# A decoder layer on one Trainium2 core: the scores of an NSA head for two key sets made together, their second parts in the two row halves of TensorE's array

## The chip, the cores and the metric

The kernel runs on one core of a Trainium2 chip. The metric is the device time of one execution in microseconds; three executions give a median.

## What is computed

One decoder layer on x (1, 256, 2048) in float32: a SwiGLU block, token mixing with two groups of heads, a second SwiGLU block, a last RMSNorm; each block has shifts, scales and gates computed from the vector c. Only the token mixing bears on the change:

- 8 MLA heads: queries and keys of 192 (128 plus 64 with rotary position), values of 128, causal softmax.
- 8 NSA heads in two groups of 4, queries and keys of 192, values of 128. Each head attends over three key sets of its group and adds the three results with gates: compressed keys (15 blocks), selected keys, window keys. With 256 positions all blocks are selected and the window covers all, so the last two are plain causal attentions with a position bias over two different key sets:

```
s_c = einsum(qi, kc)    * scale + bias     # 15 compressed keys
s_s = einsum(qi, k_sel) * scale + bias_s   # key set 1
s_w = einsum(qi, kw)    * scale + bias     # key set 2
o = gi[..., 0:1] * o_c + gi[..., 1:2] * o_s + gi[..., 2:3] * o_w
```

A score is a dot product over 192 numbers. The array contracts over at most 128 rows, so it is made as two matmuls that add into PSUM: a first part over numbers 0 to 127 and a second part over numbers 128 to 191.

## The kernel before

The program lays out every engine's queue by hand; semaphores order the engines against each other. The stages follow each other: ada projections and the first SwiGLU (gu0, dn0), the input projection (`win`), with the compression of keys and values beside it, the small projections `uq` and `ukv`, the attention, the output projection (`wout`), the second SwiGLU (gu1, dn1). In the weight stages each weight is split in two parts (ScalarE makes w_hi at L1457, VectorE w_lo at L1885) and each product is three matmuls (L810 to L812).

The compression (L1168) multiplies 32-column weights into four strips of 32 output partitions, one `l` each.

Score sets u = 0 to 15 belong to NSA heads (u // 2 is the head; u even uses key set 1 and also the compressed keys, u odd key set 2), u = 16 to 23 to MLA heads. The keys lie transposed in `kT128` (rows: numbers 0 to 127) and `kT64` (rows 0 to 63: numbers 128 to 191, rows 64 to 127: zeros, set once by GpSimd). `qkT[:, b]` holds a head's transposed queries: columns 0 to 255 the first part, columns 256 to 511 the second. `turn_q` makes it with four transposes a head; rows 64 to 127 of the second part hold the next numbers of `proj`, which the zeros of `kT64` cancel. So the second matmul runs over 128 rows. All are fp32, and the trace shows each fp32 matmul as two MATMUL instructions of the same form; a transpose is one.

The attention is a software pipeline over steps s = 0 to 26. Each engine goes through the steps in its own queue:

- TensorE in step s: `turn_q(s)` (for NSA only where s is even), `score(s-1)`, `turn_p(s-2)` (three transposes of the probabilities, L1346), `times_v(s-3)` (six instructions, L1363).
- ScalarE: `copy_q(s)` (L1791, out of PSUM into qkT), `exps(s-1)` (L1797), `copy_p(s-2)` (L1804), and in steps 10 to 13 one w_hi slot of `wout`.
- VectorE: `copy_qr(s)` (L2436, MLA only), `maxima(s-1)` (L2448: scores plus bias out of PSUM, with their maximum; after even NSA sets a copy of the compressed scores, L2454), `outputs(s-3)` (L2463 to L2474), and in steps 10 to 13 one w_lo slot. In step 16 it first makes the compressed logits (L2483, L2488).

Scores of even u lie in PSUM bank 2, of odd u in bank 3. The waits around the score: it needs the head's copied q (`qk_copied`), and its bank free, that is the maxima of u-2 (`maxed`) and, for even u, the compressed scores of the head before (`cmp_taken`). `turn_q(17)` waits for `qr_copied` of the first MLA head. For each row tile t of 128 queries, L1333 makes the first part and L1336 the second, over 128 or 256 keys (144 and 272 with the compressed ones).

Of the kernel before, what the change touches and what calls it, by code (L numbers as in the profile page):

```python
# [23 lines left out]
P = 128  # L24
# [6 lines left out]
D, SEQ, FF = 2048, 256, 5632  # L31
TT = SEQ // P
# [4 lines left out]
HEADS = 8  # L37
# [34 lines left out]
CMP_COLS = 16  # L72
# [189 lines left out]
def decoder_layer(nc, x, c, w_ada, b_ada, norm_ffn1, w1_gate, w1_up, w1_down, norm_mix, w_in,  # L262
# [21 lines left out]
    with ExitStack() as ctx:  # L284
# [105 lines left out]
        def has_cmp(u):  # L390

            return u < 2 * HEADS and u % 2 == 0

        def key_start(kx):

            return kx * SEQ + CMP_COLS * min(max(kx - 1, 0), GROUPS)

        def key_pair(T, r):

            at = key_start(2 * r) - CMP_COLS * (r == 1)  # L400
            step = SEQ + CMP_COLS * (r == 1)
            return T[:, at:at + 2 * step].rearrange("p (k n) -> p k n", k=2)[:, :, step - SEQ:step]

        def cmp_keys(T):

            return T[:, 2 * SEQ:4 * SEQ + GROUPS * CMP_COLS].rearrange("p (g n) -> p g n", g=GROUPS)[:, :, 0:CMP_COLS]

        def key_columns(u, t):

            return t * P + (t + 1) * CMP_COLS * has_cmp(u), (t + 1) * P  # L410
# [331 lines left out]
        def _(pool):  # L742
# [27 lines left out]
                    .then_inc(nrm[n]["T_lo_done"], 1)  # L770

            pool.wait_ge(mm_done, Unit("dn0", D // CW - 1).done(KF // 2 - 1))
            pool.memset(kT64[ROPE:P], 0.0).then_inc(A["pads_set"], 1)
            pool.wait_ge(A["pads_set"], 1)
            pool.memset(cmp_keys(kT128)[:, :, N_CMP:CMP_COLS], 0.0).then_inc(A["pads_set"], 1)
            pool.wait_ge(A["pads_set"], 2)
            pool.memset(cmp_keys(kT64)[0:ROPE, :, N_CMP:CMP_COLS], 0.0).then_inc(A["pads_set"], 1)
            pool.wait_ge(A["pads_set"], 3)
            for i, blocks in enumerate((kpe128, vpe, kpe64)):
                pool.memset(blocks[:, :, GROUPS * N_CMP:32], 0.0).then_inc(A["cmp_pads_set"], 1)  # L780
                pool.wait_ge(A["cmp_pads_set"], i + 1)
# [1 line left out]
                round_lo("mla", r, cqT, 2 * r)  # L783
            pool.wait_ge(mm_done, Unit("win", STAGES["win"][0] - 1).done(KD // 2 - 1))
            pool.memset(krT[0:ROPE], 0.0).then_inc(A["pads_set"], 1)
            pool.wait_ge(A["pads_set"], 4)

            for r in (3, 4):
                round_lo("mla", r, ckvT, 2 * r - 6)
# [18 lines left out]
        def _(pe):  # L808
# [373 lines left out]
            def turn_keys(r):  # L1182
                k0 = C_NK + 2 * r * DK
                pe.wait_ge(copied["win"], win_copied((k0, k0 + 2 * DK)))
                for i in range(2):
                    for t in range(TT):
                        k0 = C_NK + (2 * r + i) * DK
                        cols = slice(i * SEQ + t * P, i * SEQ + (t + 1) * P)
                        pe.transpose(ps[:, T_BANK, cols], proj[:, t, k0:k0 + P], ident[:, :])
                        mm = pe.transpose(ps[0:ROPE, T_BANK + 1, cols], proj[:, t, k0 + P:k0 + DK], ident[:, :])  # L1190
                mm.then_inc(A["k_turned"], 1)

            def turn_mla(r):
# [52 lines left out]
            def turn_rope_keys():  # L1246

                pe.wait_ge(copied["win"], 2 * STAGES["win"][0])
                pe.wait_ge(pool_step, 6 * TT)
                pe.wait_ge(A["hidT_copied"], 1)  # L1250
                pe.wait_ge(A["kc_copied"], 2)
                pe.wait_ge(A["pads_set"], 4)
                pe.wait_ge(nrm["mla"]["tmp_done"], 5)
                for t in range(TT):
                    mm = pe.transpose(ps[:, T_BANK + 1, t * P:(t + 1) * P], proj[:, t, C_KR - ROPE:C_KR + ROPE], ident[:, :])
                mm.then_inc(A["kr_turned"], 1)

            def turn_q(u):
                nsa = u < NSA
                if nsa and u % 2:  # L1260
                    return
                h = u // 2 if nsa else u - NSA
                e = h if nsa else HEADS + h
                if e > 0:
                    pe.wait_ge(A["qk_copied"], e)
                if e == HEADS:
                    pe.wait_ge(A["kr_copied"], 1)
                    pe.wait_ge(pool_step, 18 * TT)
                elif e > HEADS:
                    pe.wait_ge(A["qr_copied"], h)  # L1270
                for t in range(TT):
                    cols = slice(t * P, (t + 1) * P)
                    cols2 = slice(SEQ + t * P, SEQ + (t + 1) * P)
                    if nsa:
                        q0 = C_NQ + h * DK
                        pe.transpose(ps[:, T_BANK, cols], proj[:, t, q0:q0 + NOPE], ident[:, :])
                        mm = pe.transpose(ps[:, T_BANK, cols2], proj[:, t, q0 + NOPE:q0 + NOPE + P], ident[:, :])
                    else:
                        pe.transpose(ps[:, T_BANK, cols], q_mla[:, t, h * DK:h * DK + NOPE], ident[:, :])
                        pe.transpose(ps[:, T_BANK, cols2], kv_mla[:, t, h * 2 * P:h * 2 * P + P], ident[:, :])  # L1280
                        mm = pe.transpose(ps[:, T_BANK + 1, cols], q_mla[:, t, (h + 1) * DK - P:(h + 1) * DK], ident[:, :])
                mm.then_inc(A["q_turned"], 1)
# [28 lines left out]
            pe.wait_ge(A["vc_copied"], 2 * HPG)  # L1311


            def score(u):
                nsa = u < NSA
                h = u // 2 if nsa else u - NSA
                e = h if nsa else HEADS + h
                b = e % 2
                pe.wait_ge(A["qk_copied"], e + 1)
                if not nsa:  # L1320
                    pe.wait_ge(A["qr_copied"], h + 1)
                if u >= 2:
                    pe.wait_ge(A["maxed"], 2 * (u - 1))
                else:
                    pe.wait_ge(copied["ukv"], 2 * (STAGES["ukv"][0] - 1))
                if u >= 2 and u % 2 == 0:
                    pe.wait_ge(A["cmp_taken"], min(u // 2, HEADS))
                kx = (1 + u % 2) * GROUPS + h // HPG
                for t in range(TT):
                    c0, w = key_columns(u, t)  # L1330
                    dst = ps[:, 2 + u % 2, c0 - CMP_COLS if has_cmp(u) else c0:c0 + w]
                    keys = slice(key_start(kx) - CMP_COLS * has_cmp(u), key_start(kx) + w)
                    pe.matmul(dst, qkT[:, b, t * P:(t + 1) * P],  # L1333
                              kT128[:, keys] if nsa else qkT[:, b, SEQ:SEQ + w], start=True, stop=False)
                    q_rope = qkT[:, b, SEQ + t * P:SEQ + (t + 1) * P] if nsa else qrT[:, b, t * P:(t + 1) * P]
                    mm = pe.matmul(dst, q_rope, kT64[:, keys] if nsa else krT[:, 0:w], start=False, stop=True)  # L1336
                mm.then_inc(A["scored"], 1)

            def turn_p(u):
# [531 lines left out]
        def _(dve):  # L1871
# [450 lines left out]
            fresh_unit(Unit("win", 0), "mix", 4, 20, 1, Unit("dn0", LAST_CW), gate_b)  # L2322
            def copy_rope_keys(r):
                dve.wait_ge(A["k_turned"], r + 1)
                dve.tensor_copy(key_pair(kT64, r)[0:ROPE],
                                ps[0:ROPE, T_BANK + 1, :].rearrange("p (k n) -> p k n", k=2))\
                   .then_inc(A["kT64_copied"], 1)

            def copy_positions():
# [304 lines left out]
```

## Time and profile before

| | |
|---|---|
| Time, three runs | 2053.89 us median (2053.76 to 2054.78) |
| Profiled execution, first to last instruction | 2052.7 us |
| TensorE busy | 2019.7 us (98%), 9299 matmul instructions |
| VectorE busy | 1393.5 us (68%) |
| ScalarE busy | 876.4 us (43%) |
| GpSimd busy | 36.6 us (2%) |
| Chain that ended last | TensorE 94% |
| Of it L810, L811, L812 | 29% each |
| Attention, NSA part | from 1123 to 1168 us |

The busy time of TensorE counts from a matmul's start to its modelled end, and matmuls overlap, so the time that one holds the array is read from the distance between starts. "PE" is TensorE's matmuls, "PEld" its weight loads, DVE VectorE, ACT ScalarE, POOL GpSimd. In a timeline consecutive instructions of a kind stand in one row with their count.

### The profile page before, as it was taken

The numbers are of one execution on the slowest core, as the hardware profiler recorded it, in microseconds if no ns is written. First come the engines' busy times: TensorE is split into PE (matmuls) and PEld (weight loads), VectorE is DVE, ScalarE is ACT, GpSimd is POOL, SyncE is SP. The second block draws the span as 40 slices with busy tenths as digits, with TensorE's granted clock in tenths as the row PEclk, the third lists the DMA queues.
The fourth block names the chain that finished last, engine by engine and source line by source line (L and its number), as shares of the span: only waits on it lengthen the run. The fifth ranks groups of instructions, "written<-read, shape, count | busy, mean of one in ns | idle before, by whom it ended". The sixth has DMA issues, their size and how long they took to land.

```text
span 2052.7 us, 26825 instructions
## 1 busy us (share of the span) xinstructions
PE 2019.7 (98%) x9299; PEld 1602.7 (78%) x9299; DVE 1393.5 (68%) x1852; ACT 876.4 (43%) x1127; POOL 36.6 (2%) x56
## 2 busy tenths in 40 slices
PE   7999999999999999999999999999999999999998
PEld 4668888788888888787787878788888888888886
DVE  3557878877778888996556669777774455445454
ACT  4334344344443333543445644544444444434343
POOL 0000000000000000000005000000000000000000
PEclk8999999999999999999999999999999999999999
DMA  9988988899899889798966148599986677676654
GB/s 359 386 314 308 355 318 297 282 299 279 275 320 327 309 308 343 234 367 282 295 195 240 42 147 303 165 281 291 294 249 195 193 206 203 194 217 199 199 185 134
DMA packets 341269, 533.10 MB, mean 260 GB/s; under 512 B 80825, under 2 KB 95252, under 8 KB 340280
## 3 DMA queue, kind: packets, MB, share of 16 engines
q1 hardware_dynamic: 340280, 527.81, 77.8%
q10 hardware_dynamic: 896, 4.06, 0.5%
q8 instruction: 57, 0.93, 0.2%
q14 instruction: 36, 0.29, 0.0%
HBM read 520.04 MB, written 3.89 MB: 255 GB/s over the span
## 4 chain that ended last, share of the span: by engine, by line
PE 94%; DVE 2%; issue 1%; ACT 1%; DMA 1%; ACTq 0%; SPq 0%
PE ps L810 29%; PE ps L812 29%; PE ps L811 29%; PE ps L854 2%; PE ps L839 1%; PE ps L872 1%; DVE ada_acc L1903 1%; PE ps L1333 1%; PE ps L1336 1%; PE ps L1363 1%; DVE w_lo L1885 1%; PE ps L1168 0%; PE ps L1058 0%; ACT w_hi L1457 0%; DMA raw<-in_w_uq_dram 0%
## 5 line engine op out<-in xcount | busy, mean ns | idle before, releaser
L1457 ACT ACTIVATE w_hi<-raw 128x1024 fp32r<-128x1024 f32 (+1 forms) x657 | 689.1, 1054 | 931.5 <-PE ps L812 554.7
L1885 DVE TENSOR_TENSOR w_lo<-raw,w_hi 128x1024 fp32r<-128x1024 f32 (+1 forms) x657 | 796.4, 1220 | 402.4 <-ACT w_hi L1457 398.3
L810 PE MATMUL ps<-w_hi,hT_hi 128*128 128x512 f32 (+1 forms) x1856 | 742.0, 400 | 7.2 <-DVE hT_lo L2020 4.3
L812 PE MATMUL ps<-w_hi,hT_lo 128*128 128x512 f32 (+1 forms) x1856 | 732.1, 394 | 0.0
L811 PE MATMUL ps<-w_lo,hT_hi 128*128 128x512 f32 (+1 forms) x1856 | 732.0, 394 | 0.0
L810 PEld LDWEIGHTS ps<-w_hi,hT_hi 128*128 128x128 f32 x1856 | 350.0, 189 | 102.1 <-issue 14.2
L812 PEld LDWEIGHTS ps<-w_hi,hT_lo 128*128 128x128 f32 x1856 | 350.1, 189 | 83.8
L811 PEld LDWEIGHTS ps<-w_lo,hT_hi 128*128 128x128 f32 x1856 | 350.4, 189 | 80.0 <-issue 0.5
L1903 DVE SCALAR_TENSOR_TENSOR ada_acc<-ada_raw,silu_c,ada_acc 128x512 f32<-128x512 f32 x420 | 315.6, 751 | 8.1
L810 PE MATMUL ps<-w_hi,actT_hi 128*128 128x512 f32 x704 | 280.0, 398 | 0.0
L812 PE MATMUL ps<-w_hi,actT_lo 128*128 128x512 f32 x704 | 279.1, 396 | 0.0
L811 PE MATMUL ps<-w_lo,actT_hi 128*128 128x512 f32 x704 | 279.1, 396 | 0.0
L812 PEld LDWEIGHTS ps<-w_hi,actT_lo 128*128 128x128 f32 x704 | 132.6, 188 | 32.3
L810 PEld LDWEIGHTS ps<-w_hi,actT_hi 128*128 128x128 f32 x704 | 132.6, 188 | 32.1
L811 PEld LDWEIGHTS ps<-w_lo,actT_hi 128*128 128x128 f32 x704 | 132.6, 188 | 31.8
L1922 DVE TENSOR_REDUCE mod_cols<-ps 128x4 f32<-128x512 f32 (+1 forms) x36 | 24.8, 690 | 75.8 <-PE ps L839 75.8
L2046 DVE TENSOR_TENSOR silu_gate<-silu_gate,ps 128x512 f32<-128x512 f32 x42 | 27.0, 684 | 45.4 <-PE ps L812 45.4
L1463 ACT ACTIVATE silu_gate<-ps 128x512 f32<-128x512 f32 x42 | 22.8, 596 | 34.6 <-PE ps L812 34.6
L854 PE MATMUL ps<-ada_half,silu_pad 128*32 128x512 f32 x256 | 32.8, 653 | 0.7 <-ACT silu_pad L1610 0.7
L1797 ACT ACTIVATE probs<-probs,neg_max 128x128 f32<-128x128 f32 (+1 forms) x48 | 21.4, 447 | 23.3 <-DVE neg_max L2448 23.2
L1590 ACT ACTIVATE proj<-ps 128x512 f32<-128x512 f32 (+1 forms) x20 | 11.5, 573 | 33.3 <-PE ps L812 33.3
L2448 DVE CUSTOM_DVE_ANT_0 probs<-ps,bias_toeplitz 128x128 f32<-128x128 f32 (+1 forms) x48 | 15.2, 354 | 13.8 <-PE ps L1336 13.8
(235 smaller groups left out, 929.7 us busy)
## 6 DMA issues: line engine op xcount, KB each, us to landing
ada_raw<-in_w_ada_dram SPq DMA_DIRECT2D x224, 512.0 KB, 5.6
raw<-in_w_gate_dram SPq DMA_DIRECT2D x176, 512.0 KB, 4.8
raw<-in_w_up_dram SPq DMA_DIRECT2D x176, 512.0 KB, 5.0
raw<-in_w_down_dram SPq DMA_DIRECT2D x176, 512.0 KB, 4.8
raw<-in_w_in_dram SPq DMA_DIRECT2D x72, 512.0 KB, 5.8
ada_half<-in_w_ada_dram SPq DMA_DIRECT2D x16, 2048.0 KB, 12.7
raw<-in_w_out_dram SPq DMA_DIRECT2D x32, 512.0 KB, 5.0
actT_lo<-norm_tmp SPq DMA_DIRECT2D x240, 32.0 KB, 3.2
```

Source lines behind the costliest of these rows:

```text
L810: pe.matmul(bank, lhs_hi, rhs_hi, start=start, stop=False)
L811: pe.matmul(bank, lhs_hi, rhs_lo, start=False, stop=False)
L812: return pe.matmul(bank, lhs_lo, rhs_hi, start=False, stop=stop)
L839: mm = pe.transpose(ps[:, ADA_BANK, b * P:(b + 1) * P], acc[:, a, b * P:(b + 1) * P], ident[:, :])
L854: mm = pe.matmul(ps[32 * g:32 * g + 32, ROW_BANK[q % 2], :], silu_pad[:, k, :], ada_half[:, i % HALF_RING, kk * CW:(kk + 1) * CW], start=k ...
L1457: act.activation(part(U, w_hi, s), part(U, raw, s), ACT.Copy).then_inc(hi_done, 1)
L1463: act.activation(act_sg[:, t, :], ps[:, t, :], ACT.Silu).then_inc(gu[f]["silu_done"], 1)
L1797: act.activation(probs[:, u % 2, sl], probs[:, u % 2, sl], ACT.Exp, bias=neg_max[:, u, t:t + 1], scale=-1.0, accum_out=row_sum[:, u, t:t + ...
L1885: dve.tensor_tensor(part(U, w_lo, s), part(U, raw, s), part(U, w_hi, s).bitcast(F32), ALU.subtract)\
L1903: dve.scalar_tensor_tensor(acc[:, a, :], ada_raw[:, slot, kk * CW:(kk + 1) * CW], silu_c[:, k:k + 1], b_row[:, a, :] if k == 0 else acc[:, ...
L1922: dve.tensor_reduce(mod_cols[:, bass.ds(col * 4, 4)], ps[:, ADA_BANK, :].rearrange("p (b n) -> p b n", b=4), AX.X, ALU.add)\
L2046: dve.tensor_tensor(act_sg[:, t, :], act_sg[:, t, :], ps[:, 2 + t, :], ALU.mult)\
```

## The change

- `turn_keys(2)` (key set 2 of both groups) turns 128 numbers instead of 64, so that numbers 128 to 191 of these keys arrive in rows 64 to 127; `copy_rope_keys(2)` copies them from those rows of PSUM into rows 64 to 127 of `kT64`, at the columns where key set 1 has its own in rows 0 to 63.
- The zeros of `kT64` are no longer set; one memset less on GpSimd, and counts of `pads_set` are lower by one.
- `turn_q` makes six transposes a head instead of four: the second part of the query is put into rows 64 to 127 (a 128-wide transpose that begins 64 numbers earlier) and then over rows 0 to 63.
- `score_pair(h)` makes sets 2h and 2h+1 together, in the step of 2h; in the step of 2h+1 nothing is left to do. The four first parts come first, then the four second parts: key set 1 over rows 0 to 63 into bank 2, key set 2 over rows 64 to 127 into bank 3, alternating. Both `scored` counts are given by the last two matmuls.
- The pair needs both banks, so it waits for the maxima of 2h-1 and the compressed scores of head h-1.
- For MLA heads the scores are as before.

```diff
--- before.py
+++ after.py
@@ -770,12 +770,10 @@
                     .then_inc(nrm[n]["T_lo_done"], 1)
 
             pool.wait_ge(mm_done, Unit("dn0", D // CW - 1).done(KF // 2 - 1))
-            pool.memset(kT64[ROPE:P], 0.0).then_inc(A["pads_set"], 1)
+            pool.memset(cmp_keys(kT128)[:, :, N_CMP:CMP_COLS], 0.0).then_inc(A["pads_set"], 1)
             pool.wait_ge(A["pads_set"], 1)
-            pool.memset(cmp_keys(kT128)[:, :, N_CMP:CMP_COLS], 0.0).then_inc(A["pads_set"], 1)
+            pool.memset(cmp_keys(kT64)[0:ROPE, :, N_CMP:CMP_COLS], 0.0).then_inc(A["pads_set"], 1)
             pool.wait_ge(A["pads_set"], 2)
-            pool.memset(cmp_keys(kT64)[0:ROPE, :, N_CMP:CMP_COLS], 0.0).then_inc(A["pads_set"], 1)
-            pool.wait_ge(A["pads_set"], 3)
             for i, blocks in enumerate((kpe128, vpe, kpe64)):
                 pool.memset(blocks[:, :, GROUPS * N_CMP:32], 0.0).then_inc(A["cmp_pads_set"], 1)
                 pool.wait_ge(A["cmp_pads_set"], i + 1)
@@ -783,7 +781,7 @@
                 round_lo("mla", r, cqT, 2 * r)
             pool.wait_ge(mm_done, Unit("win", STAGES["win"][0] - 1).done(KD // 2 - 1))
             pool.memset(krT[0:ROPE], 0.0).then_inc(A["pads_set"], 1)
-            pool.wait_ge(A["pads_set"], 4)
+            pool.wait_ge(A["pads_set"], 3)
 
             for r in (3, 4):
                 round_lo("mla", r, ckvT, 2 * r - 6)
@@ -1187,7 +1185,10 @@
                         k0 = C_NK + (2 * r + i) * DK
                         cols = slice(i * SEQ + t * P, i * SEQ + (t + 1) * P)
                         pe.transpose(ps[:, T_BANK, cols], proj[:, t, k0:k0 + P], ident[:, :])
-                        mm = pe.transpose(ps[0:ROPE, T_BANK + 1, cols], proj[:, t, k0 + P:k0 + DK], ident[:, :])
+                        if r < 2:
+                            mm = pe.transpose(ps[0:ROPE, T_BANK + 1, cols], proj[:, t, k0 + P:k0 + DK], ident[:, :])
+                        else:
+                            mm = pe.transpose(ps[:, T_BANK + 1, cols], proj[:, t, k0 + P - ROPE:k0 + DK], ident[:, :])
                 mm.then_inc(A["k_turned"], 1)
 
             def turn_mla(r):
@@ -1249,7 +1250,7 @@
                 pe.wait_ge(pool_step, 6 * TT)
                 pe.wait_ge(A["hidT_copied"], 1)
                 pe.wait_ge(A["kc_copied"], 2)
-                pe.wait_ge(A["pads_set"], 4)
+                pe.wait_ge(A["pads_set"], 3)
                 pe.wait_ge(nrm["mla"]["tmp_done"], 5)
                 for t in range(TT):
                     mm = pe.transpose(ps[:, T_BANK + 1, t * P:(t + 1) * P], proj[:, t, C_KR - ROPE:C_KR + ROPE], ident[:, :])
@@ -1274,7 +1275,9 @@
                     if nsa:
                         q0 = C_NQ + h * DK
                         pe.transpose(ps[:, T_BANK, cols], proj[:, t, q0:q0 + NOPE], ident[:, :])
-                        mm = pe.transpose(ps[:, T_BANK, cols2], proj[:, t, q0 + NOPE:q0 + NOPE + P], ident[:, :])
+                        r0 = q0 + NOPE - ROPE
+                        pe.transpose(ps[:, T_BANK, cols2], proj[:, t, r0:r0 + P], ident[:, :])
+                        mm = pe.transpose(ps[0:ROPE, T_BANK, cols2], proj[:, t, q0 + NOPE:q0 + DK], ident[:, :])
                     else:
                         pe.transpose(ps[:, T_BANK, cols], q_mla[:, t, h * DK:h * DK + NOPE], ident[:, :])
                         pe.transpose(ps[:, T_BANK, cols2], kv_mla[:, t, h * 2 * P:h * 2 * P + P], ident[:, :])
@@ -1311,29 +1314,51 @@
             pe.wait_ge(A["vc_copied"], 2 * HPG)
 
 
-            def score(u):
-                nsa = u < NSA
-                h = u // 2 if nsa else u - NSA
-                e = h if nsa else HEADS + h
-                b = e % 2
-                pe.wait_ge(A["qk_copied"], e + 1)
-                if not nsa:
-                    pe.wait_ge(A["qr_copied"], h + 1)
-                if u >= 2:
-                    pe.wait_ge(A["maxed"], 2 * (u - 1))
+            def score_pair(h):
+
+                u, b, g = 2 * h, h % 2, h // HPG
+                pe.wait_ge(A["qk_copied"], h + 1)
+                if h > 0:
+                    pe.wait_ge(A["maxed"], 2 * u)
+                    pe.wait_ge(A["cmp_taken"], h)
                 else:
                     pe.wait_ge(copied["ukv"], 2 * (STAGES["ukv"][0] - 1))
-                if u >= 2 and u % 2 == 0:
-                    pe.wait_ge(A["cmp_taken"], min(u // 2, HEADS))
-                kx = (1 + u % 2) * GROUPS + h // HPG
+
+                def at(v, t):
+                    c0, w = key_columns(v, t)
+                    pad = CMP_COLS * has_cmp(v)
+                    return ps[:, 2 + v % 2, c0 - pad:c0 + w], pad, w
+
+                for t in range(TT):
+                    for v in (u, u + 1):
+                        dst, pad, w = at(v, t)
+                        k0 = key_start((1 + v % 2) * GROUPS + g)
+                        pe.matmul(dst, qkT[:, b, t * P:(t + 1) * P], kT128[:, k0 - pad:k0 + w], start=t == 0, stop=False)
+                for t in range(TT):
+                    for v in (u, u + 1):
+                        dst, pad, w = at(v, t)
+                        rows, k0 = slice(v % 2 * ROPE, (v % 2 + 1) * ROPE), key_start(GROUPS + g)
+                        mm = pe.matmul(dst, qkT[rows, b, SEQ + t * P:SEQ + (t + 1) * P], kT64[rows, k0 - pad:k0 + w],
+                                       start=False, stop=t == TT - 1)
+                        if t == TT - 1:
+                            mm.then_inc(A["scored"], 1)
+
+            def score(u):
+                if u < NSA:
+                    if u % 2 == 0:
+                        score_pair(u // 2)
+                    return
+                h, b = u - NSA, u % 2
+                pe.wait_ge(A["qk_copied"], HEADS + h + 1)
+                pe.wait_ge(A["qr_copied"], h + 1)
+                pe.wait_ge(A["maxed"], 2 * (u - 1))
+                if u % 2 == 0:
+                    pe.wait_ge(A["cmp_taken"], HEADS)
                 for t in range(TT):
                     c0, w = key_columns(u, t)
-                    dst = ps[:, 2 + u % 2, c0 - CMP_COLS if has_cmp(u) else c0:c0 + w]
-                    keys = slice(key_start(kx) - CMP_COLS * has_cmp(u), key_start(kx) + w)
-                    pe.matmul(dst, qkT[:, b, t * P:(t + 1) * P],
-                              kT128[:, keys] if nsa else qkT[:, b, SEQ:SEQ + w], start=True, stop=False)
-                    q_rope = qkT[:, b, SEQ + t * P:SEQ + (t + 1) * P] if nsa else qrT[:, b, t * P:(t + 1) * P]
-                    mm = pe.matmul(dst, q_rope, kT64[:, keys] if nsa else krT[:, 0:w], start=False, stop=True)
+                    dst = ps[:, 2 + u % 2, c0:c0 + w]
+                    pe.matmul(dst, qkT[:, b, t * P:(t + 1) * P], qkT[:, b, SEQ:SEQ + w], start=True, stop=False)
+                    mm = pe.matmul(dst, qrT[:, b, t * P:(t + 1) * P], krT[:, 0:w], start=False, stop=True)
                 mm.then_inc(A["scored"], 1)
 
             def turn_p(u):
@@ -2322,8 +2347,9 @@
             fresh_unit(Unit("win", 0), "mix", 4, 20, 1, Unit("dn0", LAST_CW), gate_b)
             def copy_rope_keys(r):
                 dve.wait_ge(A["k_turned"], r + 1)
-                dve.tensor_copy(key_pair(kT64, r)[0:ROPE],
-                                ps[0:ROPE, T_BANK + 1, :].rearrange("p (k n) -> p k n", k=2))\
+                rows = slice(0, ROPE) if r < 2 else slice(ROPE, P)
+                dve.tensor_copy(key_pair(kT64, min(r, 1))[rows],
+                                ps[rows, T_BANK + 1, :].rearrange("p (k n) -> p k n", k=2))\
                    .then_inc(A["kT64_copied"], 1)
 
             def copy_positions():
```

## Rows read from the trace of the kernel before

**Rows 1.** Busy time of a stretch: TensorE, weight loads, VectorE, ScalarE, GpSimd; granted clock.
```profile
1123.00:1142.00 19.00, 19.00 (x139) 17.52 (x138) 10.44 (x58) 12.36 (x41) 0.00 (x0) 1.00 0.00 1
```

**Rows 2.** Timeline, one NSA head: start us, us (merged rows overlap), what, idle before it.
```profile
1131.87 0.41 PE L1333 MATMUL ps<-kT,qkT 128*128 128x144 f32 x2
...
1132.12 0.41 PE L1336 MATMUL ps<-kT,qkT 128*128 128x144 f32 x2
...
1132.37 0.62 PE L1333 MATMUL ps<-kT,qkT 128*128 128x272 f32 x2
...
1132.82 0.62 PE L1336 MATMUL ps<-kT,qkT 128*128 128x272 f32 x2
...
1133.28 0.49 PE L1346 MATMUL ps<-ident,probs 128*128 128x128 f32 x3
1133.48 0.29 DVE L2448 CUSTOM_DVE_ANT_0 probs<-ps,bias_toeplitz 128x128 f32<-128x128 f32 x1 [0.74 <-PE ps L1336]
...
1134.05 0.08 DVE L2448 DVE_READ_ACCUMULATOR2_ANT neg_max<- 128x1 f32 x1
...
1134.28 0.27 PE L1276 MATMUL ps<-ident,proj 128*128 128x128 f32 x1
...
1134.55 0.61 DVE L2474 TENSOR_SCALAR proj<-ps,coef 128x128 f32<-128x128 f32 x2
...
1134.94 0.39 PE L1336 MATMUL ps<-kT,qkT 128*128 128x128 f32 x2
...
1135.16 0.60 PE L1333 MATMUL ps<-kT,qkT 128*128 128x256 f32 x2
...
1135.60 0.59 PE L1336 MATMUL ps<-kT,qkT 128*128 128x256 f32 x2
...
1136.03 0.49 PE L1346 MATMUL ps<-ident,probs 128*128 128x128 f32 x3
...
1137.03 0.29 PE L1333 MATMUL ps<-kT,qkT 128*128 128x144 f32 x1
```

**Rows 3.** Timeline of TensorE around one round of the compression.
```profile
943.72 0.40 PE L811 MATMUL ps<-w_lo,hT_hi 128*128 128x512 f32 x1
943.95 0.39 PE L812 MATMUL ps<-w_hi,hT_lo 128*128 128x512 f32 x1
944.27 1.07 PE L1168 MATMUL ps<-q_mla,kpe 128*32 128x256 f32 x16
945.27 0.50 PE L810 MATMUL ps<-w_hi,hT_hi 128*128 128x512 f32 x1
945.61 0.40 PE L811 MATMUL ps<-w_lo,hT_hi 128*128 128x512 f32 x1
```

**Rows 4.** Timeline of TensorE where transposes follow 32-row matmuls.
```profile
914.29 0.33 PE L1189 MATMUL ps<-ident,proj 128*128 128x128 f32 x1
914.46 0.27 PE L1190 MATMUL ps<-ident,proj 128*64 128x128 f32 x1
914.57 0.27 PE L1189 MATMUL ps<-ident,proj 128*128 128x128 f32 x1
```

**Rows 5.** Timeline, start of the attention: head 1's q copy, score 2.
```profile
1125.99 0.57 ACT L1791 ACTIVATE qkT<-ps 128x512 f32<-128x512 f32 x1
...
1126.64 0.49 PE L1333 MATMUL ps<-kT,qkT 128*128 128x144 f32 x2
```

**Rows 6.** Timeline of VectorE: the first maxima of sets 10 and 13.
```profile
1150.36 0.28 DVE L2448 CUSTOM_DVE_ANT_0 probs<-ps,bias_toeplitz 128x128 f32<-128x128 f32 x1
...
1161.77 0.28 DVE L2448 CUSTOM_DVE_ANT_0 probs<-ps,bias_toeplitz 128x128 f32<-128x128 f32 x1
```

**Rows 7.** Timeline: outputs of 12, first MLA q copy, score 16.
```profile
1164.56 0.61 DVE L2474 TENSOR_SCALAR proj<-ps,coef 128x128 f32<-128x128 f32 x2 [0.31 <-PE ps L1363]
...
1166.19 0.42 DVE L2436 COPY qrT<-ps 128x256 f32<-128x256 f32 x1
...
1167.90 0.39 PE L1333 MATMUL ps<-qkT 128*128 128x128 f32 x2
```

## The prediction

> **What bounds the kernel now.** I read the page first: TensorE is busy nearly all the time and nearly all of that is weight stages, which the change leaves alone. What it touches lies in the 45 us of the NSA heads' attention, from 1123 to 1168 us. The busy-time table of a stretch there [rows 1] has TensorE busy for 19.00 of 19.00 us at a granted clock of 1.00, which is the 2.4 GHz level, VectorE for 10.44 and ScalarE for 12.36. So until 1147 us the stage goes at TensorE's pace, and I read starts in the timeline, not durations (matmuls overlap). From 1147 to 1162 us it doesn't: in steps 10 to 13 ScalarE and VectorE also make a slot of w_hi and w_lo for `wout`, and three steps of that take 1161.77 - 1150.36 = 11.41 us, 3.80 each [rows 6], a ring of maxima, exponent, copy, w_hi, w_lo on those two engines. Then TensorE leads again. I call the maxima of score set u M(u).
>
> One head in the TensorE part [rows 2]: from the first score of one head to that of the next, 1137.03 - 1131.87 = 5.16 us. Each fp32 matmul is two instructions. The second parts (L1336) hold 0.25 (1132.12 to 1132.37), 0.46 (1132.82 to 1133.28), 0.22 (1134.94 to 1135.16) and 0.43 (1135.60 to 1136.03): 1.36 us a head. The first parts have the same forms, so 1.36 too.
>
> **The change, part by part.**
>
> *Second parts in two row halves.* u = 2h takes rows 0 to 63 (0.25 + 0.46 = 0.71 us), 2h+1 takes rows 64 to 127 (0.22 + 0.43 = 0.65). Side by side the longer counts: 0.71 for 1.36, 0.65 us saved. No row halves run here before; the nearest thing is the compression's L1168, whose four column strips are separate tiles too [rows 3]: 16 instructions of 256 columns between 944.27 and 945.27, where 16 of such a form in a row would hold 16 x 0.215 = 3.44 us. They run four abreast, with fp32 operands. Bounds: 0 to 0.65 saved; I take 0.65.
>
> The Trainium skill (TensorE: Matmul & The Clock Gate, Part 3, "Measured speedup vs the span model") has four row tiles at 3.07 times one, not 4. No row here shows row tiles; the column tiles lie nearer to 4. An estimate with that page's efficiency makes two halves 1.53 times as fast, 0.89 us instead of 0.71, and the sum below some 1 us longer.
>
> *Entering and leaving the halves.* L1168 starts 0.32 after the last full-width matmul (943.95 to 944.27), where the distance is 0.23 (943.72 to 943.95): 0.09 [rows 3]. Behind it the first full-width one again starts late and its follower comes 0.34 later instead of 0.23 (945.27 to 945.61), as its weights weren't loaded ahead: 0.11 more. In: 0.09 + 0.11 = 0.20, as the half tiles load 128 columns too. Out to transposes: those sixteen lasted 1.00 (944.27 to 945.27), four rounds of 0.215 are 0.86, and of the 0.14 over I put 0.09 to leaving, as on the way in; and for the load of ident or probs 0.17 - 0.11 = 0.06 (914.29, 914.46, 914.57) [rows 4]: 0.15. Together 0.35 a head; bounds 0 (overlapped) and 0.40.
>
> *Transposes.* `turn_q` makes two more per head at 0.11 each [rows 4]: +0.22. Head 0's lie in the last ukv unit, which is TensorE's pace: +0.22 on the path. The wider transposes in `turn_keys(2)`, the copy from rows 64 to 127 and one memset less on GpSimd cost or give nothing: L1189 with 128 columns and L1190 with 64 both hold 0.11 [rows 4], VectorE's copy has as many columns as before, and GpSimd has nothing to do there that anyone waits for. Were the copy late, it would cost its own length, some 0.57 by ScalarE's of 512 columns [rows 5].
>
> *Work per head:* 5.16 - 0.65 + 0.22 + 0.35 = 5.08 us, 0.08 less. Now the new order and its waits.
>
> *Start.* M(0) needed 1.41 us of scores (1131.87 to 1133.28 is the same form); now it needs the pair: 1.36 + 0.20 + 0.71 = 2.27, +0.86. That passes on: M(0), exponent, and only behind it in ScalarE's queue the copy of head 1's q. That copy ends at 1125.99 + 0.57 = 1126.56 and score 2 starts at 1126.64 [rows 5]. So head 1 starts 0.86 late; TensorE has nothing else to do, since score(1) is already made.
>
> *Steady heads.* `score_pair(h)` waits for M(2h-1), not M(2h-2), and its own M(2h+1) stands in VectorE's queue behind the outputs of 2h-2, which wait for `times_v`. From the pair's start: 2.27 + 0.15, then turn_p and times_v 1.00 (1133.28 to 1134.28), = 3.42; outputs start 0.27 behind (1134.28 to 1134.55), at 3.69, and hold 0.61; VectorE starts the next a little before their end, so M(2h+1) starts at about 4.25. A set of maxima takes 0.65 (1133.48 to 1134.05 + 0.08), a wake-up 0.06: next pair at 4.96. TensorE is ready at 5.08. So the wait fits, by 0.12 us. Behind that wait are queued turn_p, times_v and all of TensorE. Heads 1 to 3: 3 x -0.08 = -0.24.
>
> *Entry to the slow ring.* It starts at M(9), before 1136.23 - 1131.87 = 4.36 after its head's start (scores end at 1136.03, plus the 0.20 from 1133.28 to 1133.48), now 4.25: -0.11. Inside the ring a pair starts 0.71 behind M(2h-1) and its scores land 2.27 + 0.20 later, 3.18 in all, against 3.80 to the next maxima [rows 6]: hidden, with 0.62 to spare. Late by here: 0.86 - 0.24 - 0.11 = 0.51, and 0.22 for head 0's transposes: 0.73.
>
> *Exit.* Before, score 16 (the first MLA head) starts 1167.90 - 1161.77 = 6.13 behind M(13) [rows 6, 7]. Score 14 had run while the ring turned; pair 7 can't, it waits for M(13). Now from M(13): 0.71, pair 2.42, turn_p and times_v 1.00, wake-up 0.27 = 4.40 to the outputs of 12. Before, those started at 1164.56, and 2.05 later (1166.19 + 0.42) VectorE had copied the first MLA q, behind the memset and compressed logits. `turn_q(17)` waits for that copy: 4.40 + 2.05 + 0.06, and six transposes of 0.11: 7.17. +1.04.
>
> *Sum:* 0.73 + 1.04 = +1.77 us. The profiled execution, span 2052.7, would become 2054.5; the median of the runs lies 1.2 above that span, so 2053.9 + 1.8 = 2055.7. MLA heads and everything behind are TensorE-bound and unchanged, so nothing gives it back.
>
> **Rivals.**
> 1. *The halves don't run side by side.* Then every pair is 0.65 longer, which counts at the start, in three heads, at M(9) and at the exit: 6 x 0.65 = 3.9, 2055.7 + 3.9 = 2059.6, and slower than noise. The place is L1336's successor; it decides when less than 40% of the overlap comes (1.77 + 6 x 0.39 = 4.1). Against it: the column strips [rows 3]. For it: both halves of the array write through the same columns, which no row here shows.
> 2. *Half the overlap.* The two instructions of each fp32 matmul follow each other on one half, and starts stay in program order, so only neighbours overlap: 0.25/2 + 0.25/2 + 0.46/2 + 0.46/2 + 0.43/2 = 0.92 instead of 0.71. 6 x 0.21 = 1.3: 2057.0. Against: the sixteen of L1168 took 1.00 us [rows 3], where such an order would need nine rounds of 0.215, 1.9. The Trainium skill (the same page and part, "The mechanism") has matmuls start and end strictly in program order; between the two instructions of one fp32 matmul the strips don't bear that out.
> 3. *The switches are free.* -0.35 at the same six places, -2.1: 2053.6. For it: a full queue could hide the load. Against: both switches are visible in rows 3 and 4.
> 4. *Faster by more than noise.* All overlap and no switch save 8 x (0.65 - 0.22) = 3.4 us, less than 0.2% of 2054 even with no new wait.
>
> **How the numbers follow.** 0.2%, about what a measurement can tell from no change, is 4.1 us. Forecast 0.60 (2054.7 to 2056.6), rival 2 0.18, rival 3 0.09, rival 1 0.12, anything else 0.01. The range takes in rivals 3 and 2 and the runs' own scatter, and leaves rival 1 out: 2053.5 to 2057.9. Faster 0.01, same 0.87, slower 0.12.
>
> **What would show it.** Second parts of u and u+1 start within some hundredths of each other and their block holds 0.7 us; L1346 or L1363 follows 0.15 late; a head's period is 5.1; TensorE waits for ScalarE's qkT copy before head 1, for M(odd) hardly at all before head 4, and for VectorE's qrT copy before score 16; score 16 starts near 1169.7. A block of 1.3 us is rival 1, of 0.9 rival 2. Wrong altogether if the stages behind 1190 us move: I found no reason.

## The result, and the profile after

| | before | after |
|---|---|---|
| Time, median of 21 runs each | 2054.78 us | 2057.83 us |
| Ratio after to before | | 1.0016, 95% interval 1.0010 to 1.0022 |
| Profiled execution, first to last instruction | 2052.7 us | 2054.4 us |
| First NSA score to first MLA score | 44.75 us | 47.72 us |

The kernel got slower, by 3.05 us between the medians and by 3.3 us by the ratio (2.1 to 4.5 by its interval): less than 0.2%, but more than the 1.8 us forecast. The spans of the two profiles don't show it rightly: the first matmul over `actT` starts at 576.9 us before and 575.5 after, in a part that the change doesn't touch. There the granted clock differs between the two executions (it stays at 1.00 from 35.9 us on before, from 28.3 us on after), which I take for the reason. I therefore compare one stretch, from the first NSA score to the first MLA score. From there to the start of the last matmul it lasts the same, 874.70 us before and 874.72 after.

The lines of the changed kernel answer so: L1336 makes the first parts, L1341 the second parts, L1277, L1279 and L1280 the six transposes, L1371 turns p, L1388 multiplies v, L2474 is the maxima, L2462 the first MLA q copy, L1822 the exponent, L1816 the q copy, L1482 and L1910 w_hi and w_lo.

One head of the TensorE-bound part, timeline of TensorE (start us, us, what); it answers to [rows 2]:

```profile
1131.33 1.52 PE L1336 MATMUL ps<-kT,qkT 128*128 128x144 f32 x8
1132.78 0.97 PE L1341 MATMUL ps<-kT,qkT 64*128 64x144 f32 x8
1133.68 0.55 PE L1371 MATMUL ps<-ident,probs 128*128 128x128 f32 x3
1134.06 0.83 PE L1388 MATMUL ps<-proj,probsT 128*128 128x128 f32 x6
1134.73 0.27 PE L1277 MATMUL ps<-ident,proj 128*128 128x128 f32 x1
1134.84 0.27 PE L1279 MATMUL ps<-ident,proj 128*128 128x128 f32 x1
...
1136.39 0.41 PE L1336 MATMUL ps<-kT,qkT 128*128 128x144 f32 x2
```

Eight second-part instructions hold 0.90 us (1132.78 to 1133.68), switches included, where they held 1.36 us without any; the next head comes after 5.06 us instead of 5.16. The forecast was 5.08. The slow part is not. Busy time of stretches (TensorE, weight loads, VectorE, ScalarE, GpSimd; then the granted clock), and the timeline of TensorE:

```profile
1123.00:1142.00 19.00, 18.39 (x144) 14.99 (x143) 9.94 (x60) 11.83 (x42) 0.00 (x0) 1.00 0.00 1
1151.00:1154.00 3.00, 1.31 (x9) 1.05 (x9) 1.98 (x6) 1.98 (x4) 0.00 (x0) 1.00 0.49 167
1154.00:1159.00 5.00, 4.78 (x22) 3.33 (x23) 2.80 (x12) 2.39 (x7) 0.00 (x0) 0.66 0.39 125
```

```profile
1151.04 0.55 PE L1371 MATMUL ps<-ident,probs 128*128 128x128 f32 x3 [0.31 <-ACT probs L1822]
1151.42 0.93 PE L1388 MATMUL ps<-proj,probsT 128*128 128x128 f32 x6
1154.22 2.57 PE L1336 MATMUL ps<-kT,qkT 128*128 128x144 f32 x8 [1.87 <-issue]
1156.72 1.63 PE L1341 MATMUL ps<-kT,qkT 64*128 64x144 f32 x8
1158.29 0.55 PE L1371 MATMUL ps<-ident,probs 128*128 128x128 f32 x3
...
1162.95 1.60 PE L1336 MATMUL ps<-kT,qkT 128*128 128x144 f32 x8 [1.79 <-issue]
1164.47 0.97 PE L1341 MATMUL ps<-kT,qkT 64*128 64x144 f32 x8
```

TensorE is idle for 1.87 us ahead of pair 6, after a stretch in which it worked only in bits. Then the granted clock drops: 0.66 is a mean of 1.00 and of 0.5, the level of 1.2 GHz, which the trace's clock record holds for 3.4 us from 1154.7, 0.5 us behind the end of the idle time. Pair 6 lasts 4.06 us to the next instruction, pair 7 at full clock 2.42. In the kernel before the clock was 1.00 from 36 to 2046 us.

### The profile page after: what moved, and what is told of

The parts are those of the page before. It is cut to its first block, busy times and chain, and to the rows that moved or that the text cites. A ratio compares the mean times of both kernels' runs of the same rounds, so it can differ in the third digit from the quotient of the medians.

```text
span 2054.4 us, 26848 instructions
## 1 busy us (share of the span) xinstructions
PE 2018.7 (98%) x9315; PEld 1598.2 (78%) x9315; DVE 1393.2 (68%) x1852; ACT 876.7 (43%) x1127; POOL 35.2 (2%) x55
## 3 DMA queue, kind: packets, MB, share of 16 engines
q10 hardware_dynamic: 896, 4.06, 0.5%
## 4 chain that ended last, share of the span: by engine, by line
PE 94%; DVE 2%; issue 1%; ACT 1%; DMA 1%; ACTq 0%; SPq 0%; DVEq 0%
PE ps L808 29%; PE ps L810 29%; PE ps L809 29%; PE ps L852 1%; PE ps L837 1%; PE ps L870 1%; DVE ada_acc L1928 1%; DVE w_lo L1910 1%; PE ps L1388 1%; PE ps L1336 1%; PE ps L1166 0%; PE ps L1056 0%; DMA raw<-in_w_uq_dram 0%; PE ps L1341 0%; ACT w_hi L1482 0%
## 5 line engine op out<-in xcount | busy, mean ns | idle before, releaser
L1482 ACT ACTIVATE w_hi<-raw 128x1024 fp32r<-128x1024 f32 (+1 forms) x657 | 689.4, 1054 | 925.0 <-PE ps L810 547.6
L1910 DVE TENSOR_TENSOR w_lo<-raw,w_hi 128x1024 fp32r<-128x1024 f32 (+1 forms) x657 | 796.6, 1220 | 409.6 <-ACT w_hi L1482 405.7
L1822 ACT ACTIVATE probs<-probs,neg_max 128x128 f32<-128x128 f32 (+1 forms) x48 | 21.4, 447 | 26.1 <-DVE neg_max L2474 26.1
L2474 DVE CUSTOM_DVE_ANT_0 probs<-ps,bias_toeplitz 128x128 f32<-128x128 f32 (+1 forms) x48 | 15.2, 354 | 16.2 <-PE ps L1341 12.2
```

Source lines behind the costliest of these rows:

```text
L1482: act.activation(part(U, w_hi, s), part(U, raw, s), ACT.Copy).then_inc(hi_done, 1)
L1822: act.activation(probs[:, u % 2, sl], probs[:, u % 2, sl], ACT.Exp, bias=neg_max[:, u, t:t + 1], scale=-1.0, accum_out=row_sum[:, u, t:t + ...
L1910: dve.tensor_tensor(part(U, w_lo, s), part(U, raw, s), part(U, w_hi, s).bitcast(F32), ALU.subtract)\
```

## The experiments

All stretches below are from the first NSA to the first MLA score.

| kernel | time to before | stretch, us | clock fall in it |
|---|---|---|---|
| before | 1 | 44.75 | no |
| the change, four profiles | 1.0016, 1.0013, 1.0015 | 47.72, 46.61, 47.57, 47.27 | pair 6, no, pair 6, pair 6 |
| with idle time filled, three profiles | 1.0013 | 46.60, 46.60, 46.60 | no, no, no |
| pairs over full rows | 1.0030 | 47.84 | no |
| half rows unpaired | 1.0023 | 49.40 | no |
| logits later | 1.0010 | 45.75 | no |
| early maxima | 1.0001 | 44.49 | no |
| early maxima, logits later | 0.9999 | 43.39 | no |
| the same over full rows | 1.0001 | 44.05 | no |

The 95% intervals reach 0.0009 to each side, 0.0006 in the first comparison of the change and 0.0011 for pairs over full rows. Each stretch comes from one profile, so each kernel in the last six rows has its clock seen once.

### Does idle TensorE time lower the clock?

Theory C in the expectations: the idle time of TensorE beside a lightly used stretch lets the clock fall, and the slow pair then delays the ring; without the fall the stretch would be near 46.6 us. The changed kernel again:

> The changed kernel once more. The stretch from the first NSA score to the first MLA score lasted 44.75 us before and 47.72 in the profile of the change, where the granted clock was 0.5 for 3.4 us, over pair 6 (heads' pairs count from 0), after TensorE had stood idle for 1.87 us. Theory C (the idle stretch lets the clock fall): a second profile shows the fall in or near pair 5, 6 or 7 again and a stretch of 47.4 to 48.5; if by chance it doesn't fall, the stretch is 46.6. Theory W (pair 6 is slow for another reason): 47.7 at a clock of 1.00 throughout. Time: 1.001 to 1.002 of before.

Measured: 1.0013 (1.0004 to 1.0022), 46.61 us and a clock of 1.00 over pair 6. The fall that theory C expected didn't come back, though the same idle time of 1.87 us stood ahead of pair 6; the stretch is what it gave for that case. Theory W is out: pair 6 is slow only where the clock is low.

The same with TensorE's idle time filled by matmuls that nobody reads (the rest is computed as before):

```diff
                 u, b, g = 2 * h, h % 2, h // HPG
+                if h in (6, 7):
+                    pe.wait_ge(A["kr_copied"], 1)
+                    for _ in range(2):
+                        pe.matmul(ps[:, T_BANK + 1, :], ident[:, :], kT128[:, 2 * SEQ:4 * SEQ], start=True, stop=True)
                 pe.wait_ge(A["qk_copied"], h + 1)
```

> The change, with two idle-time matmuls (fp32, 512 columns, identity times keys, 4 instructions of 0.43 us, into a PSUM bank that nobody reads at that time) ahead of pair 6 and ahead of pair 7. Theory C: the clock stays at 1.00, pair 6 takes 2.4 us instead of 4.1, the stretch from first NSA to first MLA score is 46.6 us instead of 47.7, time 1.1 us below the change. Theory W (the clock is not what makes pair 6 late): pair 6 stays at 4 us, and the extra matmuls, 1.7 us in a gap of 1.87, leave the stretch at 47.7 or make it longer.

Measured: 46.60 us, 1.0013 (1.0004 to 1.0022), so the 1.1 us less than the change doesn't show in the ratio. Timeline of TensorE:

```profile
1152.32 0.93 PE L1392 MATMUL ps<-proj,probsT 128*128 128x128 f32 x6
1153.08 1.88 PE L1323 MATMUL ps<-kT,ident 128*128 128x512 f32 x4
1155.12 1.60 PE L1340 MATMUL ps<-kT,qkT 128*128 128x144 f32 x8
1156.64 0.97 PE L1345 MATMUL ps<-kT,qkT 64*128 64x144 f32 x8
1157.54 0.55 PE L1375 MATMUL ps<-ident,probs 128*128 128x128 f32 x3
```

The filler (L1323) stands where the idle time was, and pair 6 takes 2.42 us. As the change without filler had been without a fall once too, both ran again:

> The changed kernel a third time, for the clock. Of its two profiles one had the granted clock at 0.5 for 3.4 us over pair 6 (stretch 47.7) and one had none (46.6). If the fall depends on where the idle stretch ahead of pairs 6 and 7 lies in time and not on the program alone, this profile shows one of the same two stretches, or one with a fall over pair 7, and nothing between 46.7 and 47.2. Time again 1.001 to 1.002 of before.

> The change with idle-time matmuls ahead of pairs 6 and 7, a second profile. Theory C: the clock stays at 1.00 from 1100 us on, the stretch is 46.60 as in its first profile. If the fall comes by chance whatever TensorE does, some of these profiles show one and 47.6.

> The same a third time: theory C 46.60 and no fall; chance, by the two falls in three profiles of the change itself, a fall in two of three.

> The changed kernel a fourth time: 46.61 without a fall or 47.6 to 47.7 with one over pair 6 (a fall over pair 7: 47 to 48.5); in three profiles so far two falls over pair 6.

Measured for the change: 1.0015 (1.0006 to 1.0024) and 47.57 us, then 47.27 us, each time with a fall over pair 6. The third and fourth profile of the change, busy time and clock:

```profile
1151.00:1157.00 6.00, 4.21 (x33) 3.20 (x32) 4.21 (x14) 3.48 (x9) 0.00 (x0) 1.00 0.26 87
1157.00:1161.00 4.00, 3.61 (x15) 2.72 (x16) 2.36 (x7) 2.29 (x6) 0.00 (x0) 0.57 0.41 131
```

```profile
1151.00:1157.00 6.00, 3.92 (x32) 3.05 (x32) 4.51 (x16) 3.48 (x9) 0.00 (x0) 1.00 0.27 87
1157.00:1161.00 4.00, 3.90 (x18) 2.50 (x19) 2.25 (x6) 2.00 (x6) 0.00 (x0) 0.64 0.38 131
```

The expectation that nothing would lie between 46.7 and 47.2 held, but the fourth profile missed its own (47.6 to 47.7 with a fall over pair 6): its fall began within the first parts (they last 2.00 us there, 3.01 in the third profile, 1.60 at full clock) and cost less. With filler, three profiles have no fall and agree to 0.01 us; without, three of four have one, over the same pair, costing 1.11, 0.96 and 0.66 us. The fall begins 0.24 us ahead of the end of the idle time in the third profile, 0.47 behind it in the first and 1.06 behind it in the fourth.

So theory C holds as far as seven profiles can tell; three of four against none of three is not proof by count. The idle time doesn't bring a fall each time, either: pairs over full rows and logits later, further down, have the same 1.87 us ahead of pair 6 and no fall in their one profile, and the 1.4 to 1.87 us ahead of pair 7 are followed by none in any of the six. What decides between executions was not tested.

The mean granted clock of a whole execution, on record for every one that was timed, says something too, though not where the clock fell. It is 0.993 or 0.994 in 15 of 44 executions of the change, and never under 0.995 in 13 with filler and in 78 of the kernel before (logits later and the last kernel of the table have one such each). The ratios don't separate the change from the filler (1.0013 for both in the same comparison); the 0.7 us that the fall costs on average is below what they resolve.

### What do half rows and order cost by themselves?

Order alone; the changed kernel's `score_pair` in the kernel before, with this for its second parts:

```diff
-                        rows, k0 = slice(v % 2 * ROPE, (v % 2 + 1) * ROPE), key_start(GROUPS + g)
-                        mm = pe.matmul(dst, qkT[rows, b, SEQ + t * P:SEQ + (t + 1) * P], kT64[rows, k0 - pad:k0 + w],
+                        k0 = key_start((1 + v % 2) * GROUPS + g)
+                        mm = pe.matmul(dst, qkT[:, b, SEQ + t * P:SEQ + (t + 1) * P], kT64[:, k0 - pad:k0 + w],
```

> The new order alone: pairs as in the change, but second parts over 128 rows padded with zeros, four transposes per head, no switch of the array's tiling. If half rows run side by side (0.65 us saved per pair for 0.22 of transposes and 0.35 of switches), a pair lasts 2.72 us instead of 2.35 to the next instruction, heads follow each other every 5.26 us (the maxima of the odd set decide, not TensorE's 5.16) instead of 5.06, M(0) comes 0.45 later than in the change, and the stretch is 47.9 us with the clock up, 50 if it falls over pair 6. If half rows saved nothing, pair, period and stretch are those of the change or less.

Measured: 47.84 us, heads every 5.33 (5.26 expected), the pair 2.79, and 2.72 in pair 0, ahead of which TensorE isn't kept waiting. Timeline of TensorE (L1338 is the second parts, L1368 turns p):

```profile
1131.38 1.60 PE L1333 MATMUL ps<-kT,qkT 128*128 128x144 f32 x8
1132.81 1.52 PE L1338 MATMUL ps<-kT,qkT 128*128 128x144 f32 x8
1134.17 0.49 PE L1368 MATMUL ps<-ident,probs 128*128 128x128 f32 x3
...
1136.70 0.48 PE L1333 MATMUL ps<-kT,qkT 128*128 128x144 f32 x2
```

So by these profiles the pair order alone costs 3.1 us, and the half rows give 1.2 of it back in this stretch. As forecast, heads follow at the pace of the odd set's maxima, not of TensorE. The time ratio, 1.0030 (1.0019 to 1.0041), is more than this profile's 3.1 us explain (1.0015). The profiled execution is the fastest of the seven, 2056.1 us, and the others took 2059.2 to 2062.3; whether the clock fell in them wasn't seen.

Half rows alone; in the changed kernel, `score(u)` as before, per set, except for:

```diff
+                pad, rows = CMP_COLS * has_cmp(u), slice(u % 2 * ROPE, (u % 2 + 1) * ROPE)
+                for t in range(TT):
...
+                    pe.matmul(ps[:, 2 + u % 2, c0 - pad:c0 + w], qkT[:, b, t * P:(t + 1) * P], kT128[:, k0 - pad:k0 + w],
+                              start=t == 0, stop=False)
+                for t in range(TT):
...
+                    mm = pe.matmul(ps[:, 2 + u % 2, c0 - pad:c0 + w], qkT[rows, b, SEQ + t * P:SEQ + (t + 1) * P],
+                                   kT64[rows, k0 - pad:k0 + w], start=False, stop=t == TT - 1)
```

> The half rows alone: sets 2h and 2h+1 in their own steps as before, each with its second part on its own 64 rows, so that never two halves run together. By the switch cost read from the trace (0.35 in and out) each set is 0.35 longer and each head has 0.22 of transposes more: heads follow every 5.16 + 0.92 = 6.1 us, the stretch is 44.75 + about 5 = 50 us. The second part of a set holds the array 0.71 (even) and 0.65 us (odd), as over 128 rows. Rival: the two instructions of a matmul or the two query tiles overlap on one half by themselves, then the second parts last clearly less than 0.71 and 0.65, and the period is 5.5 or less.

Measured: 49.40 us, heads every 6.06, time 1.0023 (1.0014 to 1.0032). Timeline of TensorE (L1348 is the second parts, L1359 turns p):

```profile
1135.62 0.87 PE L1343 MATMUL ps<-kT,qkT 128*128 128x144 f32 x4
1136.41 0.97 PE L1348 MATMUL ps<-kT,qkT 64*128 64x144 f32 x4
1137.31 0.55 PE L1359 MATMUL ps<-ident,probs 128*128 128x128 f32 x3
1137.70 0.83 PE L1376 MATMUL ps<-proj,probsT 128*128 128x128 f32 x6
```

Four second-part instructions on one half hold 1137.31 - 1136.41 = 0.90, and in the changed kernel eight of them, four on each half, hold the same 0.90. That is the overlap, complete. Without it the switches are pure loss: heads take 0.90 us more than before, 0.22 for the transposes and twice 0.34. The Trainium skill (TensorE: Matmul & The Clock Gate, Part 3, "Measured speedup vs the span model") has four row tiles at 3.07 times one, for another width and row count; these two halves of 64 rows run at 2 times one, and for this case the measurement decides.

### What makes the exit and the ring late?

```diff
@@ VectorE, step loop
-                if s == NSA:
-                    cmp_logits()
                 ...
                     maxima(s - 1)
+                if s == NSA:
+                    cmp_logits()
```

> The change, with VectorE's compressed logits (memset and two additions, 1.0 us) in step 16 moved behind the copy of the first MLA head's q and the maxima of set 15. Theory: at the exit TensorE waits 0.65 us for that copy because it is queued behind the logits; now it waits for nothing, the first MLA score comes 0.7 to 0.85 earlier and the stretch from first NSA to first MLA score is 45.8 to 45.9 us, or 47.0 if the clock falls to 0.5 over a pair. Rival: the copy waits for something else as well (the outputs of set 12), then the stretch stays at 46.6 or 47.7.

Measured: 45.75 us, 1.0010 (1.0000 to 1.0019). The q copy ran right behind the outputs of set 12 and TensorE no longer waited for it: 0.86 us less than 46.61.

```diff
-                if 0 <= s - 1 < last:
+                if NSA <= s - 1 < last:
                     maxima(s - 1)
+                elif s - 1 < NSA and s % 2:
+                    maxima(s - 1)
+                    maxima(s)
```

> The change, with both maxima of a head made one behind the other on VectorE, in the odd step, ahead of the outputs of set 2h-2. If what the pair costs in the slow ring and at the exit is its wait for the odd set's maxima, queued behind outputs and a w_lo slot, pairs 6 and 7 no longer wait for them, every second round of the ring loses its maxima-to-exponent part (0.9 us each), and the stretch falls from 46.6 to between 43.7 and 45.0 us, at or below the 44.75 of before. TensorE-bound heads still follow every 5.06. Rival: the ring is held by exponent, copy and w_hi on ScalarE alone, the pair's wait is covered, and the stretch stays within 0.5 of 46.6.

Measured: 44.49 us, 1.0001 (0.9992 to 1.0010). From pair 5 to pair 6 it took 6.33 us instead of 7.72. Waits of the changed kernel's profile without a fall, and of this one, over the ring and the exit:

```profile
ACT probs L1822 <- DVE neg_max L2474: 8.1, 6, 1.9
...
PE ps L1336 <- issue: 3.7, 2, 1.9
...
PE ps L1282 <- DVE qrT L2462: 0.6, 1, 0.6
```

```profile
ACT probs L1822 <- DVE neg_max L2474: 4.7, 3, 1.7
...
PE ps L1282 <- DVE qrT L2462: 1.0, 1, 1.0
...
PE ps L1336 <- ACT qkT L1816: 1.0, 2, 0.5
```

The pairs' wait for maxima ("issue" is a wait that no record names; the code's is `maxed`) is gone; what is left ahead of them is 0.5 us each for ScalarE's copy of q. The first MLA q copy now holds TensorE up for 1.0 us, so the edit of the logits belongs to it:

> Both edits of the two runs before together. If the exit wait for the q copy is still there with early maxima, it goes: the stretch is 0.3 to 0.8 below that of early maxima alone, 43.2 to 44.5, and time 0.5 to 1 us under the kernel before. Rival: with pair 7 early, TensorE is the last at the exit and the logits are covered; then the two runs' stretches are equal.

Measured: 43.39 us, 1.36 below the kernel before. Its time, 0.9999 (0.9990 to 1.0008), can't tell that from no change: the 0.5 to 1 us expected are not shown, and I claim no faster kernel from it. What the half rows add to this version:

> Early maxima and later logits as in the run that had both, but with full padded rows, four transposes and no switch: what is left to the half rows. TensorE's work per head by the trace is 5.16 us against 5.06, a pair 2.72 against 2.35. Theory: the half rows give 0.1 a head in the TensorE-bound part and little elsewhere, so the stretch from first NSA to first MLA score is 43.39 + 0.4 to 0.9 = 43.8 to 44.3 us, still below the 44.75 of before, and the gain belongs to the order of VectorE's queue. Rival: half rows are what makes early maxima pay, then it is above 44.75.

Measured: 44.05 us, heads every 5.15, time 1.0001 (0.9992 to 1.0010). So the gain over before, 0.70 us of it, comes without half rows, from the pair order together with VectorE's; the half rows are worth another 0.66 in the stretch, less the 0.22 that their transposes for head 0 cost ahead of it. Whether VectorE's logits moved back would help the kernel before as well, with no pairs at all, was not run.

## Why the prediction was wrong, point by point

The failed steps are three: the term for the ring, put at nothing ("hidden, with 0.62 to spare"), which cost 0.21 us in each profile and 0.66 to 1.11 more in three of four; the exit, 0.19 too small; and the 4.1 us that were said to be what a measurement can tell from no change, where the first comparison told 3.3 from none.

- **Side by side, 0.65 saved:** right, shown by the unpaired halves. Rivals 1 and 2 are out. The sign by which the prediction would have known rival 2 was drawn wrongly: it asked for a block of 0.7 us and put 0.9 down to rival 2, but by its own sum the block is 0.71 + 0.11 + 0.09 = 0.91 to the next instruction, and rival 2's would be 1.12. Measured: 0.90. By the sign alone one would have chosen rival 2; the unpaired halves and the head's period settle it.
- **Switches, 0.35:** right. From the first parts to the second there is 0.09 more than the columns take; the eight second parts hold 0.90, 0.19 over their 0.71, which is the late second weight load and the way out; and the second transpose behind them comes 0.06 late. Together 0.34. Rival 3 is out, and with it rival 4, which needed free switches.
- **Transposes, 0.22 and head 0's on the path:** right; in the last ukv unit they stand one behind the other, 0.11 each.
- **Start, +0.86:** +0.82 (heads 0 to 1: 3.49 before, 4.31 after). **Heads 1 to 3, -0.24:** -0.25. **Entry to the ring, -0.11:** -0.15.
- **In the ring "hidden, with 0.62 to spare":** wrong twice. First, the ring begins 0.21 late. The step looked at VectorE's maxima only and left out that ScalarE's copy of head 5's q stands ahead of the exponent of set 9. Counted from the start of head 4, that copy starts 4.27 instead of 3.21: 0.22 of it are the two transposes, the rest is the pair that now stands ahead of them. The maxima of set 9 come at 4.21 instead of 4.36, so they no longer hide it. With pairs over full rows and four transposes the exponent starts 0.32 behind the maxima and the next maxima come 3.80 on, not late. Timeline of the change without a fall, and of before:

```profile
1149.28 0.28 DVE L2474 CUSTOM_DVE_ANT_0 probs<-ps,bias_toeplitz 128x128 f32<-128x128 f32 x1
1149.34 0.60 ACT L1816 ACTIVATE qkT<-ps 128x512 f32<-128x512 f32 x1
...
1149.83 0.39 ACT L1822 ACTIVATE probs<-probs,neg_max 128x128 f32<-128x128 f32 x1
```

```profile
1145.39 0.58 ACT L1791 ACTIVATE qkT<-ps 128x512 f32<-128x512 f32 x1
...
1146.54 0.29 DVE L2448 CUSTOM_DVE_ANT_0 probs<-ps,bias_toeplitz 128x128 f32<-128x128 f32 x1 [1.07 <-PE ps L1336]
...
1146.87 0.40 ACT L1797 ACTIVATE probs<-probs,neg_max 128x128 f32<-128x128 f32 x1 [0.90 <-DVE neg_max L2448]
```

  The exponent used to start 0.33 behind the maxima, now 0.55; the next maxima came 3.82 behind those of set 9, now 4.02.
- Second, the cover was worked out at full clock. Making both scores in one go left TensorE nothing to do in the other step, and I took that idle time as free. The falls stand beside it. A pair of 4.06 instead of 2.42 is 1.64 longer; with 0.62 of cover 1.02 would be left, and 1.10 go into the ring: set 12's maxima start 4.91 behind set 11's, where 3.81 is the ring's pace. This is the larger miss: 0 forecast, 0.66 to 1.11 where it happens, in three of four profiles.
- **Exit, +1.04:** 7.36 behind M(13) instead of 6.13, +1.23. The chain was right to the link (pair, p, v, outputs, logits, q copy, transposes); 4.49 instead of 4.40 to the outputs of 12, and 0.14 instead of 0.06 from the q copy to the transposes make up most of the 0.19.

```profile
1164.73 0.28 DVE L2474 CUSTOM_DVE_ANT_0 probs<-ps,bias_toeplitz 128x128 f32<-128x128 f32 x1
...
1165.46 1.60 PE L1336 MATMUL ps<-kT,qkT 128*128 128x144 f32 x8 [1.87 <-issue]
...
1170.85 0.41 DVE L2462 COPY qrT<-ps 128x256 f32<-128x256 f32 x1
...
1171.40 0.30 PE L1282 MATMUL ps<-ident,q_mla 128*128 128x128 f32 x1 [0.65 <-DVE qrT L2462]
...
1172.09 0.39 PE L1360 MATMUL ps<-qkT 128*128 128x128 f32 x2
```

The steps sum to 0.82 - 0.25 - 0.15 + 0.21 + 1.23 = 1.86 in the stretch, 46.61 measured; with 0.22 ahead of it 2.1, forecast 1.8. With the falls, 0.7 on the mean of four profiles, 2.8 us, 1.0013: inside the intervals of all three comparisons (1.0016, 1.0013, 1.0015). The forecast of "within 0.2%" held as a bound, and the median, 2057.8, lies just within the range of 2053.5 to 2057.9. But 1.8 us lies below the interval's 2.1 to 4.5, and "same" was given 0.87 because 4.1 us was taken for the least that can be told. 21 runs each told 0.0006, 1.2 us, so even the forecast's own 1.8 us would have come out as a slowing. What failed is the price of the idle time and of the late q copy, that resolution, and a likelihood of 0.01 for anything that the sum doesn't contain.

## What to carry to other kernels

Two half-row matmuls run together at full worth even in fp32, but what the edit costs is decided by the queues around it: price switches, extra transposes and above all what now waits for the larger block. When two blocks are merged into one step, the step beside it becomes idle, so list each later queue's order again (here VectorE's maxima, logits and outputs) and reorder it with the change: by one profile each that was worth 3.2 us (46.61 to 43.39), the half rows 0.4 (0.66 less 0.22). And idle time on TensorE next to a stretch that has only little slack may not be free: look whether the matmuls behind it would still fit at half clock.

## What the runs showed of the hardware

- Matmuls on rows 0 to 63 and 64 to 127, each fp32 with 128 to 272 columns, run fully side by side into two PSUM banks: eight instructions in 0.90 us, as long as four on one half.
- A switch between full rows and half rows holds TensorE about 0.09 each way; the first weights behind it aren't loaded ahead, another 0.09 to 0.11, and 0.06 for transposes.
- The granted clock went to 0.5 for 3.4 us inside a kernel that keeps TensorE 98% busy, around the end of 1.87 us of idle time that followed a lightly used stretch. It did so over pair 6 in three of the changed kernel's four profiles, in none of the two other kernels profiled with the same idle time there, and with two idle-time matmuls in none of three.
